# Hybrid decoder step on one core: the sample rows of projection slabs two to five as packed float32 products

## The edit

Slab 0 keeps its five tiles. In slabs 1 to 4, `token_chunk` runs the four prompt tiles only: 12 matmuls in a chunk in place of 15. The 32 sample rows of slab s + 1 are computed ahead of chunk 4 of slab s by `sample_rows(s + 1)`: eight float32 matmuls straight from the ring's weights, with `xs` as stationary operand (the sample columns of x times the gain, made by one new DVE instruction in each layer). Chunk k's result goes to column group k % 4, so the bank holds, on its 128 partitions, four partial sums of 32 rows. It is bank 6 for slab 1 and bank 4 for the others. ACT copies the bank to `row_parts` (`keep_parts`, L830; this buffer lies in the one that held `pen_s`). `fold_rows(s)` then adds the four parts by one float32 product with `fold`, four 32 x 32 identities below each other, into bank 4; it stands ahead of chunk 1 in slabs 1 to 3, and ahead of chunk 6 in slab 4. `token_tile(s, 4)` empties that bank as before, now ahead of the four prompt tiles of its slab. New waits of PE: for the next slab's arrival and for the emptied bank 4 ahead of `sample_rows`, and for ACT's copy ahead of `fold_rows`. The counts in POOL's and SP's waits are adapted.

```diff
+ROWS_AT, FOLD_AT = 4, (None, 1, 1, 1, 6)
...
+        pen_s, row_parts = mask_buf[0:NS, :], mask_buf[:, 0:512]
...
+        def tile_unit(s, t):
+            return 1 + 5 * s + (t if s == 0 else (t + 1) % 5) + 1
...
                     if k >= 4:
-                        pool.wait_ge(s_w_used, 7 * s + k - 3)
+                        pool.wait_ge(s_w_used, 8 * s + k - 3)
                     elif k == 3 and 1 <= s < 4:
                         pool.wait_ge(s_out_done, 1 + 5 * s)
                     elif 1 <= s < 4:
-                        pool.wait_ge(s_w_used, 7 * (s - 1) + k + 5)
+                        pool.wait_ge(s_w_used, 8 * (s - 1) + k + 6)
+                    elif s == 4 and k == 0:
+                        pool.wait_ge(s_w_used, 8 * 3 + ROWS_AT + 1)
...
+                def keep_parts(s):
+                    act.wait_ge(s_w_used, 8 * (s - 1) + ROWS_AT + 1)
+                    act.activation(row_parts, ps(6 if s == 1 else 4), ACT.Copy).then_inc(s_tail_copied, 1)
...
+                def sample_rows(s):
+
+                    slab_arrived(pe, 1 + s)
+                    if s >= 2:
+                        pe.wait_ge(s_out_free, tile_unit(s - 1, 4))
+                    for k in range(KT):
+                        q = k % 4
+                        mm = pe.matmul(ps(6 if s == 1 else 4)[NS * q:NS * q + NS, :], xsv[:, k, :], slab_view(1 + s)[:, k, :],
+                                       start=(k < 4), stop=(k >= 4))
+                    mm.then_inc(s_w_used, 1)
+
+                def fold_rows(s):
+
+                    if s == 1:
+                        pe.wait_ge(s_out_free, tile_unit(0, 4))
+                    pe.wait_ge(s_tail_copied, s)
+                    pe.matmul(ps(4)[0:NS, :], fold[:, :], row_parts, start=True, stop=True).then_inc(s_out_done, 1)
+
-                def token_chunk(s, k, tiles=range(5)):
+                def token_chunk(s, k, tiles=None):
...
+                    last = 4 if s == 0 else 3
+                    if tiles is None:
+                        tiles = range(last + 1)
+                    if 0 in tiles and k == ROWS_AT and s < 4:
+                        sample_rows(s + 1)
+                    if 0 in tiles and k == FOLD_AT[s]:
+                        fold_rows(s)
...
-                    pe.wait_ge(s_out_free, (1 + 5 * 4 + 2, 1 + 5 * 4 + 4)[m] if m < 2 else n - 1)
+                    pe.wait_ge(s_out_free, (tile_unit(4, 1), CONV0)[m] if m < 2 else n - 1)
...
-                    token_chunk(3, i // 2, range(0, 3) if i % 2 == 0 else range(3, 5))
+                    token_chunk(3, i // 2, range(0, 2) if i % 2 == 0 else range(2, 4))
...
-                    token_chunk(*fill[b][0], range(0, 3))
+                    token_chunk(*fill[b][0], range(0, 2))
                     turn_index_keys(b, 1)
-                    token_chunk(*fill[b][0], range(3, 5))
+                    token_chunk(*fill[b][0], range(2, 4))
...
+                dve.tensor_tensor(xsv, xv[:, :, SEQ:T], vT[:, 32:32 + KT].unsqueeze(2).broadcast_to([P, KT, NS]), ALU.mult)
...
+                for q in range(4):
+                    dve.tensor_copy(fold[NS * q:NS * q + NS, :], ident[NS * q:NS * q + NS, NS * q:NS * q + NS])
```

More of the change, by code:

```diff
@@ L267, in build @@
         pen = sb("pen", 3 * SEQ)
-        pen_s = sb("pen_s", KEYS, NS)
+        mask_buf = sb("mask_buf", KEYS)
         con = sb("con", NCONST)
@@ L278, in build @@
         small = sb("small", 400)
+        fold = sb("fold", NS)
+        xs = sb("xs", KT * NS)
         tiny = sb("tiny", 64, 8)
@@ L303, in build @@
         xv = x[:, :].rearrange("p (k t) -> p k t", k=KT)
+        xsv = xs[:, :].rearrange("p (k t) -> p k t", k=KT)
         xnv = xn[:, :].rearrange("p (k t) -> p k t", k=KT)
@@ L589, in _ @@
                 load_keys(6)
-                sp.wait_ge(s_tail_copied, 1)
+                sp.wait_ge(s_tail_copied, 5)
                 sp.dma_start(O["conv_p"][lay, 0, :, :].rearrange("a j c -> (a j) c"), tail_rows[0:3, :]).then_inc(s_stored, 16)
@@ L651, in cast_feature @@
                     if m == 0:
-                        pool.wait_ge(s_w_used, 7 * 4 + 6)
+                        pool.wait_ge(s_w_used, 8 * 4 + 6)
                     elif m == 1:
@@ L803, in token_tile @@
                     r = TILES[t][1]
-                    act.wait_ge(s_out_done, 1 + 5 * s + t + 1)
+                    act.wait_ge(s_out_done, tile_unit(s, t))
                     for c, m, dst in parts:
@@ L814, in token_slab @@
                 def token_slab(s, parts, func=ACT.Identity):
-                    for t in range(5):
+                    for t in range(5 if s == 0 else 4):
                         token_tile(s, t, parts, func)
+                def keep_parts(s):
+                    act.wait_ge(s_w_used, 8 * (s - 1) + ROWS_AT + 1)
+                    act.activation(row_parts, ps(6 if s == 1 else 4), ACT.Copy).then_inc(s_tail_copied, 1)
                 def conv_silu(m):
@@ L861, in _ @@
                 act.activation(gr[2], gr[2], ACT.Ln, bias=1.0).then_inc(s_gate_log, 1)
-                token_slab(0, [(0, 512, qi[:, :, 0:8, :])])
+                token_parts = [[(0, 512, qi[:, :, 0:8, :])],
+                               [(256 * a, 256, qk[:, :, 4 * a:4 * a + 4, :].rearrange("p t (c b) d -> p t b c d", c=2)) for a in range(2)],
+                               [(0, 256, qk[:, :, 8:12, :]), (256, 256, va)], [(0, 512, mv[:, :, :, 0:P])], [(0, 512, mo)]]
+                keep_parts(1)
+                token_slab(0, token_parts[0])
+                token_tile(1, 4, token_parts[1])
                 act.wait_ge(s_gate_rows_ready, 1)
@@ L867, in _ @@
                 act.activation(winter, winter, ACT.Exp).then_inc(s_gate_exps, 1)
-                token_slab(1, [(256 * a, 256, qk[:, :, 4 * a:4 * a + 4, :].rearrange("p t (c b) d -> p t b c d", c=2)) for a in range(2)])
+                keep_parts(2)
+                token_slab(1, token_parts[1])
                 def copy_index(i):
@@ L893, in _ @@
                 copy_index(1)
+                token_tile(2, 4, token_parts[2])
                 copy_index(2)
@@ L898, in _ @@
                 copy_index(5)
-                token_slab(2, [(0, 256, qk[:, :, 8:12, :]), (256, 256, va)])
+                keep_parts(3)
+                token_slab(2, token_parts[2])
                 for n in range(3 * IH):
@@ L908, in _ @@
                                    scale=HD ** -0.5).then_inc(s_relu_done, 1)
+                    if n == 7:
+                        token_tile(3, 4, token_parts[3])
+                    if n == 19:
+                        keep_parts(4)
                 def copy_index_keys(b):
@@ L927, in _ @@
                 copy_index_keys(1)
-                token_slab(3, [(0, 512, mv[:, :, :, 0:P])])
+                token_slab(3, token_parts[3])
                 copy_index_keys(2)
@@ L935, in _ @@
                 copy_index_keys(7)
-                token_slab(4, [(0, 512, mo)], ACT.Sigmoid)
+                token_tile(4, 4, token_parts[4], ACT.Sigmoid)
+                token_slab(4, token_parts[4], ACT.Sigmoid)
                 relu_sample(1)
@@ L1089, in token_chunk @@
                         if k == 0 and s >= 1:
-                            pe.wait_ge(s_out_free, 1 + 5 * (s - 1) + t + 1)
+                            pe.wait_ge(s_out_free, tile_unit(s - 1, t))
                         for q, (v, w) in enumerate(((xh, high), (xl, high), (xh, low))):
@@ L1094, in token_chunk @@
                             mm.then_inc(s_out_done, 1)
-                        elif t == 4:
+                        elif t == last:
                             mm.then_inc(s_w_used, 1)
@@ L1452, in mem_score @@
                               start=True, stop=True).then_inc(s_mem_s, 1)
-                pe.wait_ge(s_tail_copied, 1)
+                pe.wait_ge(s_tail_copied, 5)
                 mem_score(0)
```

## The computation

```python
def project(x, g_mix_l, w_in_l):
    p = rmsnorm(x, g_mix_l) @ w_in_l
    parts, start = [], 0
    for width in PROJ_SPLITS:
        parts.append(p[..., start:start + width])
        start += width
    return parts
```

## Where the time went without the edit

| | |
|---|---|
| median of 3 runs | 1996.36 us (1992.14 to 1996.87) |
| the profiled execution, its own time | 1991.14 us |
| its span | 1989.5 us |
| mean granted TensorE clock | 0.947 |
| share of the span busy: PE, DVE, POOL, ACT | 91%, 60%, 26%, 22% |
| HBM traffic | 89 GB/s over the span |

### Its profile

How to read it: one execution, slowest core, us unless ns; L and a number is a source line. 1 busy time by engine, 2 the same in 40 slices (tenths; PEclk the granted TensorE clock), 3 DMA queues, 4 the chain that set the end, 5 groups by cost and what they waited for, 6 DMA issues and landing times. The chain is left out here.

```text
span 1989.5 us, 31453 instructions
## 1 busy us (share of the span) xinstructions
PE 1815.5 (91%) x11995; PEld 1539.8 (77%) x11995; DVE 1203.6 (60%) x2100; ACT 445.3 (22%) x938; POOL 524.5 (26%) x484
## 2 busy tenths in 40 slices
PE   6999899876899999999979989998678999999997
PEld 5765577643599999989967556775447999999997
DVE  5677997579135555555466789867662455554653
ACT  2233224333221000050033232352341200001300
POOL 3544430224421211100056434203245111111000
PEclk9999899687999999999989999996689999999999
DMA  6120410316522222233322122112463222232333
GB/s 208 57 85 14 126 43 1 109 52 205 175 85 85 85 86 86 72 72 89 97 103 93 42 66 75 43 43 67 121 198 132 67 85 85 94 98 78 72 88 117
DMA packets 194951, 179.27 MB, mean 90 GB/s; under 512 B 42502, under 2 KB 168822, under 8 KB 194022
## 3 DMA queue, kind: packets, MB, share of 16 engines
q1 hardware_dynamic: 188646, 160.37, 26.3%
q0 software_dynamic: 6144, 16.79, 2.9%
HBM read 162.94 MB, written 14.18 MB: 89 GB/s over the span
## 5 line engine op out<-in xcount | busy, mean ns | idle before, releaser
L1170 PE MATMUL psum<-x_high,w_split_odd 128*128 128x272 f32 x1408 | 238.5, 289 | 2.3 <-DVE x_low L2050 2.3
L1170 PE MATMUL psum<-x_high,w_split_even 128*128 128x272 f32 x1408 | 237.6, 288 | 0.0
L778 POOL TENSOR_TENSOR rawr<-rawr,pen 128x544 f32<-128x544 f32 x44 | 98.5, 2239 | 467.1 <-ACT rawr L1059 467.1
L1151 PE MATMUL psum<-h_high,w_split_even 128*128 128x272 f32 x1232 | 205.0, 288 | 1.7 <-issue 1.7
L1170 PEld LDWEIGHTS psum<-x_high,w_split_odd 128*128 128x128 f32 x1408 | 199.9, 189 | 3.3 <-issue 3.1
L1170 PEld LDWEIGHTS psum<-x_high,w_split_even 128*128 128x128 f32 x1408 | 199.6, 189 | 0.0
L662 POOL TENSOR_TENSOR ring_low<-ring,h_high 128x512 fp32r<-128x512 f32 (+1 forms) x112 | 195.4, 1745 | 9.0
L1092 PE MATMUL psum<-h_high,x_high 128*128 128x512 f32 (+1 forms) x400 | 170.6, 426 | 17.0 <-DVE x_low L1632 17.0
L1151 PEld LDWEIGHTS psum<-h_high,w_split_even 128*128 128x128 f32 x1232 | 173.5, 188 | 2.6 <-issue 2.5
L2054 DVE TENSOR_TENSOR rawr<-psum,pen 128x544 f32<-128x544 f32 x44 | 31.9, 725 | 228.1 <-PE psum L1170 215.0
L1092 PE MATMUL psum<-h_high,x_low 128*128 128x512 f32 (+1 forms) x400 | 162.6, 407 | 0.0
(11 more groups left out here) (382 smaller groups left out, 3524.7 us busy)
## 6 DMA issues: line engine op xcount, KB each, us to landing
ring<-in_w_gate_up_dram SPq DMA_DIRECT2D x44, 1024.0 KB, 7.0
ring<-in_w_in_dram SPq DMA_DIRECT2D x15, 2048.0 KB, 8.0
ring<-in_w_down_dram SPq DMA_DIRECT2D x16, 1408.0 KB, 7.2
ring<-in_w_out_dram SPq DMA_DIRECT2D x4, 2048.0 KB, 8.8
x_spill<-x SPq DMA_DIRECT2D x2, 2176.0 KB, 11.6
x<-x_spill SPq DMA_DIRECT2D x2, 2176.0 KB, 12.8
R<-in_cache_kidx_dram SPq DMA_DIRECT2D x128, 32.0 KB, 1.8
ring<-in_state_C_dram SPq DMA_DIRECT2D x16, 256.0 KB, 4.5
```

Source lines behind the costliest of these rows:

```text
L778: pool.tensor_tensor(sig(f), sig(f), rstd_ffn.rearrange("p (h t) -> p h t", h=2), ALU.mult).then_inc(s_silu_scaled, 1)
L1151: mm = pe.matmul(out[:, 512 * hf:512 * hf + HALF], down_part(c, w)[:, cols], v[:, HALF * hf:HALF * hf + HALF], start=(k == 0 and q == 0), ...
L1170: mm = pe.matmul(out[:, 512 * hf:512 * hf + HALF], w_part(f, w)[:, k, u, :], v[:, k, HALF * hf:HALF * hf + HALF], start=(k == 0 and q == 0 ...
```

## Forecast, written ahead of the run

PE and DVE alternate as bound, with SP holding PE in the last part; layer one -1.15 and layer two -0.85 sum to -2.0 us, from median 1996.36 to 1994.4 us; own range 1992 to 1996.5, wide range 1987 to 2001.

## Timing with the edit

Run time stayed within half a per cent, down by 0.3%.

| | before | changed |
|---|---|---|
| median of 20 runs each | 1994.94 us | 1988.5 us |
| ratio, 95% interval | | 0.997, 0.9955 to 0.9984 |
| the profiled execution's span | 1989.5 us | 1985.4 us |
| mean granted clock | 0.947 | 0.943 |

By the medians the change is worth 6.4 us of 1995; by the interval of the ratio it lies between 3.2 and 9.0. The forecast had its sign and took it for 2.0. `sample_rows` is L1115, `fold_rows` L1124, the chunks L1144, the index dots L1313, the turnings L1324, DVE's norm L1779 to L1788, its rotation L1724 to L1729, its ReLU sums L1803.)

A forecast was written before the change was run, and what follows sets the result against it.

The forecast's parts named there:

- Rivals 1 and 2: `sample_rows`: column groups do not overlap, 7.2 us each, 2026 us, chance 0.04; packing gives threefold, 1997.7 us, chance 0.08.
- rival 3: Whole program: PE is the bound everywhere, so -20.6 us, 1975.8 us; chance 0.04.
- Rival 5: Low clock lasts into the convolution or comes elsewhere, 1 to 2 us a stretch, up to +4, 2000 us; chance 0.10.
- DVE's start: Attention queries after slab 1: one tile saved, two `sample_rows` and one fold paid, so DVE starts 0.64 us earlier.
- DVE's norm and rotation: DVE's stretch from the queries to the first ReLU sum: works without a gap, only carries its earlier start onward.
- rival 4: POOL and DVE meet at other moments, 2 or 3 us a layer either way, 1988 to 2000 us; chance 0.12.
- without a gap: DVE from its start on the attention queries (102.56 us) to the first ReLU sum (140.44) was read as never waiting.
- signs of being wrong: DVE waits between queries and first ReLU sum, PE waits ahead of `sample_rows` or a fold, or span moves over 6 us.
- The ReLU sums: 141.84 to 172.4 us: chunks 1 to 5 of slab 3, with one fold and one `sample_rows`, -0.5 us.
- PE at the sample scores: End of the key-turning part: -1.85 - 0.70 + 0.59 + 1.1 = -0.85 us; -1.95 with the clock full.
- The wait for b = 7: PE's wait for key pages in the turnings: grows from 1.62 to about 3.2 us, low clock expected behind it.
- The end of the stage: DVE's read of the sample scores: DVE last in layer one, -1.15 us; PE last in layer two, -0.85.

The follow-up runs named there:

- e2: Changed kernel with the eight `sample_rows` products for slabs 1, 2 and 4 issued twice; ratio to the kernel before 1.0028 (1.0005 to 1.0052).
- e12: Changed kernel with POOL's subtraction in slabs 2 and 3 cut from 512 to 8 columns, outputs differ; ratio to the kernel before 0.9912 (0.9879 to 0.9945).
- e7: Kernel before with ten of sixteen rounds of the prompt's picks, output differs; ratio to the kernel before 0.9978 (0.9957 to 0.9999).
- e10: Changed kernel with 26 unused products filling PE's wait ahead of the third pair of index dots; ratio to the kernel before 0.9962 (0.9948 to 0.9975).
- e11: Kernel before with 17 unused products filling PE's wait ahead of the third pair of index dots; ratio to the kernel before 0.9966 (0.9944 to 0.9988).
- e6: Changed kernel with ten of sixteen rounds of the prompt's picks, output differs; ratio to the kernel before 0.9979 (0.9955 to 1.0002).
- e9: Kernel of e5 with 11 unused products ahead of `sample_rows(4)` in PE's wait; ratio to the kernel before 0.9945 (0.9928 to 0.9962).
- e5: Changed kernel with `sample_rows(4)` moved into PE's wait before the third index dots, slab 3's fold one chunk earlier; ratio to the kernel before 0.9908, median 1979.8 us.
- e1: Changed kernel with the eight `sample_rows` products for slab 3 issued twice; ratio to the kernel before 0.9979 (0.9959 to 1.0).
- e4: Changed kernel with `sample_rows(4)` moved to chunk 7 of slab 3 and slab 3's fold to chunk 0; ratio to the kernel before 0.9993 (0.9978 to 1.0009).

## Afterwards

### Why the forecast was right in sign and small in size

The measured 1988.5 us lies 5.9 below the forecast's 1994.4, in its wide range (1987 to 2001) but outside its own range of 1992 to 1996.5 (whose good end, -4.4, adds up to -4.2 from its terms). Of the 5.9 us, 1.4 is the base: 20 runs put the kernel before at 1994.94, three had put it at 1996.36. That the total was in range is in part luck, since some terms were missed in opposite directions:

- **The price of a packed piece** held: 1.85 us measured at full clock, 1.94 forecast. So did the fold, 0.98 us (1.05 forecast), where the clock was full. Rivals 1 and 2 (7.2 and 2.5 us a piece) are out, and so is rival 3 (1975.8 us). Rival 5's low clock in the convolution didn't come either: the granted clock was 1.00 there.
- **DVE's start** came 1.0 us earlier in both layers counted from the layer's first load. Over all executions with either order up to there it is 77.05 us on average in six layers of the old and 76.5 in eighteen of the new, 0.5 less against 0.64 forecast. e2 shows the mechanism: two pieces more move it by 3.7 us and over.
- **DVE's norm and rotation** is the term that was missed: I let DVE "go on" with its gain up to the copy, at the same duration, and the stretch takes 1.1 us less in each layer. This is rival 4's mechanism, on its better side. In layer one, fourteen operations carry 8.6 us over their time without POOL in the changed kernel and 10.6 in the kernel before, and DVE's wait for ACT inside is 0.9 us longer (3.13, was 2.22). So "without a gap" was a misreading: that wait stood in the kernel before too, and DVE having waits there was one of my signs of being wrong. e12 shows that POOL is what lengthens the operations, most of it with the subtraction and the rest with the cast. It came out the same in all kernels with the new order, with pieces of 1.85 or 7 us; what sets the phase was not tried.
- **The ReLU sums**, -0.5 forecast, measured -0.1 and -1.4. The same program took 33.3 us in layer two of the kernel before and 31.8 in layer two of e7, so the -1.4 is no measure of the change. At full clock (e10, e11) it is -0.6, so the count of matmuls was right. I gave this stretch no clock term, though the earlier trace rows have the wait that brings it down.
- **PE at the sample scores**, -0.85 forecast, was -3.85 in layer one: the step that failed most. The wait for b = 7 was to grow to 3.2 us and bring the low clock; it fell to 1.34 us with the clock full. The waits ahead of it (3.04 and 3.34 us) had the low clock behind them, and the slower matmuls there took up PE's lead on the pages. SP's chain came 2.1 us earlier (-1.85 forecast), and from the first convolution tile to the scores PE took 17.0 us and not 18.5: the kernel before ran the start of it at a granted clock of 0.61, the changed one at 1.00. That 1.5 us is not the change's, since the kernel before took 17.0 in layer two. The waits for pages were to grow by 6 us and hardly changed (9.1 to 8.6 in layer one, 8.8 to 8.9 in layer two), PE's idle time between 28 and 262 us rose by 6.3 and not by 8, and the clock over the turnings went from 0.94 to 0.86.
- **The end of the stage.** In layer two I took PE as last; DVE is, in both, so -0.85 was the wrong term. DVE brought -1.5, not the -2.5 it seemed to allow. This is rival 4 again, on its worse side: the three taps fell beside POOL, 5.15 us against 3.16, and so did the rotation of the keys, 1.5 us longer than before. One operation of it in layer two, before and changed, is shown below. In layer one both had cost that already. DVE's copy as the gate there was forecast, and e6 and e7 show it: 3.4 us on PE, 2.2 let through.

```profile
1168.53 0.28 DVE L1675 TENSOR_TENSOR proj<-proj,rawr 32x128 f32<-32x128 f32 x1
...
1165.34 1.34 DVE L1728 TENSOR_TENSOR proj<-proj,rawr 32x128 f32<-32x128 f32 x1
```

- **Behind the copy** another 0.2 and 0.5 us came that I had not counted.

So the stage brought 4.4 us where 2.0 stood, with DVE's norm (2.2 in two layers) as the largest part of the difference. What stays open is how a stage's gain reaches the whole time: e9 beside e5, and e6 beside e7, have shorter stages and show no such gain in the ratios, while e5 shows more than its stage brought.

### What to carry to other kernels

Ask of each place whether work there is on the path before moving it: the same 1.85 us cost nothing ahead of a wait (e1), their full price behind it (e2), and moving one such piece into the wait made the best kernel here (e5). Moving a reader of a shared buffer moves the engine that waits to overwrite it, and with it a contention (e4). When matmuls are removed ahead of waits, read the granted clock of the stretch beside its busy time, since the gain can return as slower matmuls. Before crediting a change with a gain behind a wait, fill the same wait in the kernel before: here that alone brought as much (e11).

### What the runs showed of the hardware that was not expected

**DVE beside POOL.** An operation of 512 columns with two operands in SBUF takes 0.69 us alone. One that starts inside a subtraction or a cast of POOL ends 0.54 to 0.56 us behind the end of POOL's instruction: in the kernel before, the changed one and e12 that holds for all 60 such operations of the norm and rotation that had over 0.1 us of POOL's instruction still ahead of them. So the price is at most 0.4 us beside a cast and at most 1.1 beside a subtraction, and it depends on when the operation starts. The reduction with one operand beside a subtraction stays at 0.67 (110.00 in the changed kernel). The "GPSIMD Engine Reference" of the Trainium skill (1, the table's row on SBUF interfaces) says that DVE operations with two SBUF inputs contend with GpSimd. The trace agrees, for the cast as for the subtraction, and without most of the subtraction the stretch of 36.8 us was 5.2 shorter (e12).

**The same wait, either clock.** The kernel before, layer one and layer two, at the same instructions. PE's timelines and a stretch of each:

```profile
419.81 0.91 PE L1451 MATMUL psum<-x,qk 128*128 128x384 f32 x2 [0.60 <-DVE R L1936]
420.65 1.98 PE L1443 MATMUL psum<-R,proj 32*128 32x512 f32 x4
...
1394.63 1.64 PE L1451 MATMUL psum<-x,qk 128*128 128x384 f32 x2 [0.60 <-DVE R L1936]
1396.20 3.78 PE L1443 MATMUL psum<-R,proj 32*128 32x512 f32 x4
```

```profile
420.00:426.00 6.00, 5.76 (x30) 3.59 (x29) 5.76 (x12) 1.16 (x3) 2.59 (x4) 1.00 0.01 1
1396.40:1402.40 6.00, 6.00 (x15) 3.46 (x16) 2.50 (x5) 0.94 (x2) 2.33 (x3) 0.50 0.00 1
```

The last two waits of PE are alike to 0.02 us (1.47 and 1.45 us, then 0.60), and the granted clock behind them is 1.00 (2.4 GHz) in one layer and 0.50 (1.2) in the other. What lay further back was not alike: over the 14.8 us ahead the granted clock was 0.88 in layer one, where it then stayed full, and 1.00 in layer two, where it fell, with PE busy 10.7 us in both. The rest of a layer, in code that nothing changed, took from 719.7 to 726.1 us in layer one of the fourteen profiled executions and from 727.4 to 736.2 in layer two. A gain of a few us in one stage needs either many runs or, as here, marks within the stage.
